# Memory roots on keys and values, one low part on VectorE, and the result scaled and sent by two engines

### What does this kernel compute?

```python
def rms_norm(x, g):
    xf = x.astype(jnp.float32)
    y = xf * lax.rsqrt(jnp.mean(xf * xf, axis=-1, keepdims=True) + NORM_EPS)
    return (y * g.astype(jnp.float32)).astype(x.dtype)

def memory_cross_attention(h, mem_h, w_q, w_kv, w_o):
    b, s, _ = h.shape
    m = mem_h.shape[1]
    q = (h @ w_q).reshape(b, s, XATTN_HEADS, XATTN_HEAD_DIM)
    kv = (mem_h @ w_kv).reshape(b, m, 2, XATTN_HEADS, XATTN_HEAD_DIM)
    k, v = kv[:, :, 0], kv[:, :, 1]
    sc = jnp.einsum("bqhd,bkhd->bhqk", q, k).astype(jnp.float32) * (XATTN_HEAD_DIM ** -0.5)
    pr = jax.nn.softmax(sc, axis=-1)
    o = jnp.einsum("bhqk,bkhd->bqhd", pr, v.astype(jnp.float32)).astype(h.dtype)
    return o.reshape(b, s, D_MODEL) @ w_o

x = x + 0.5 * swiglu(rms_norm(x, ffn1_norm_g), ...)
x = x + concat(ssd_mixer(...), diff_attention(...)) @ w_out      # from rms_norm(x, mix_norm_g)
m = rms_norm(mem, mem_norm_g)
x = x + memory_cross_attention(rms_norm(x, xattn_norm_g), m, w_q, w_kv, w_o)
x = x + 0.5 * swiglu(rms_norm(x, ffn2_norm_g), ...)
return rms_norm(x, final_norm_g)
```

### What does the change do?

- The memory is split into high and low parts after its gain alone, and the copy of the high part stands at q = 5, not 6. The sum of squares is asked of TensorE at q = 6, not 5, and two matmuls more give the same sums as a column per token (r_tok).
- GpSimd multiplies the keys by the roots after each key copy; the copy of the values takes the root of its token as scale.
- The low part of the piece ("o", 2) is made by VectorE, not by GpSimd.
- At the end ScalarE scales and sends the second half of the result; VectorE and SyncE keep the first.

```diff
@@ -72,7 +72,7 @@
 RAW = ["A0", "G0", "G1", "C0", "Z2"] * 2 + ["E0", "E1", "F0", "F1", "A0", "G0", "G1", "C0", "Z2"]
 RAW += [LATER[n % 12] for n in range(PIECES - len(RAW))]
 
-BY_POOL = [PIECE_OF["o", 2], PIECE_OF["o", 3], PIECE_OF["gu", 1]]
+BY_POOL = [PIECE_OF["o", 3], PIECE_OF["gu", 1]]
 HIGH = ["D0", "D1", "C1"] * 6
 HIGH += [("Z0", "D0", "D1", "C1")[n % 4] for n in range(PIECES - len(HIGH))]
 
@@ -219,7 +219,7 @@
     (memX,), _ = run(W0, ("memX", [P, KT, M], F32))
     (mem_l,), _ = run(W0, ("mem_l", [P, KT, M], F32R))
     (mem_sq, mem_h), _ = run(W0 + 16384, ("mem_sq", [P, KT, M], F32), ("mem_h", [P, KT, M], F32R))
-    (r_mem,), _ = run(CR0 + 18432, ("r_mem", [P, 2, M], F32))
+    (r_mem, r_tok), _ = run(CR0 + 18432, ("r_mem", [P, 2, M], F32), ("r_tok", [P, 3, 2], F32))
     (kmT, vm), _ = run(Z0, ("kmT", [P, KT, M], F32), ("vm", [P, 2, D], F32))
 
     (pr, att, aT), top = run(XH0, ("pr", [P, 2, 2, S], F32), ("att", [P, 2, S], F32), ("aT", [P, 2, KT, P], F32))
@@ -301,8 +301,8 @@
         sc_done, nm_done, exp_done, comb_done, at_tr, aT_done, pv_done = (sem(n) for n in (
             "sc_done", "nm_done", "exp_done", "comb_done", "at_tr", "aT_done", "pv_done"))
 
-        msq_done, msq_added, msum_done, mem_scaled, mem_hi, mem_lo, mkv_out = (sem(n) for n in (
-            "msq_done", "msq_added", "msum_done", "mem_scaled", "mem_hi", "mem_lo", "mkv_out"))
+        msq_done, msq_added, msum_done, mem_gained, mem_hi, mem_lo, mkv_out, keys_rooted = (sem(n) for n in (
+            "msq_done", "msq_added", "msum_done", "mem_gained", "mem_hi", "mem_lo", "mkv_out", "keys_rooted"))
 
 
         nsq_done, ninv_done, nroot_done = sem("nsq_done"), sem("ninv_done"), sem("nroot_done")
@@ -540,9 +540,8 @@
 
                     sp.wait_ge(xo_done, 2)
                     sp.dma_start(gfin[:], gfin_d).then_inc(s_first_mem_gfin, 16)
-            for n in range(2):
-                sp.wait_ge(res_done, n + 1)
-                sp.dma_start(out[:, n * HALF:(n + 1) * HALF], res[:, n * HALF:(n + 1) * HALF]).then_inc(s_out, 16)
+            sp.wait_ge(res_done, 1)
+            sp.dma_start(out[:, 0:HALF], res[:, 0:HALF]).then_inc(s_out, 16)
             sp.wait_ge(s_out, 32)
 
         @block.scalar
@@ -758,9 +757,6 @@
                     act.wait_ge(xs_tr, 1)
                     nc.scalar.activation(xs_n[:].rearrange("p h d -> p (h d)"), PS[:, 2], ACT.Copy).then_inc(xsn_done, 1)
                 else:
-                    if q == 6:
-                        act.wait_ge(rs_inv, 3)
-                        nc.scalar.activation(r_mem[:, 1], r_mem[:, 0], ACT.Sqrt).then_inc(rn_done, 1)
                     act.wait_ge(g_done, q + 1)
                     if q >= 3:
                         act.wait_ge(yo_done, q - 2)
@@ -773,7 +769,11 @@
                     act.wait_ge(v_proj, TC)
                     nc.scalar.activation(mem_sq[:], memX[:], ACT.Square).then_inc(msq_done, 1)
                 if q == 6:
-                    act.wait_ge(mem_scaled, 1)
+                    act.wait_ge(rs_inv, 3)
+                    nc.scalar.activation(r_tok[:, 2], r_tok[:, 1], ACT.Sqrt)
+                    nc.scalar.activation(r_mem[:, 1], r_mem[:, 0], ACT.Sqrt).then_inc(rn_done, 1)
+                if q == 5:
+                    act.wait_ge(mem_gained, 1)
                     nc.scalar.activation(mem_h[:], memX[:], ACT.Copy).then_inc(mem_hi, 1)
 
             def split(kind, n):
@@ -811,7 +811,7 @@
             def values_out(j):
                 used(act, "mv", 2 * j + 1)
                 for m in range(2):
-                    nc.scalar.activation(vm[:, m, j * HALF:(j + 1) * HALF], PS[:, 4 + 3 * m], ACT.Copy).then_inc(mkv_out, 1)
+                    nc.scalar.activation(vm[:, m, j * HALF:(j + 1) * HALF], PS[:, 4 + 3 * m], ACT.Copy, scale=r_tok[:, 2, m:m + 1]).then_inc(mkv_out, 1)
 
             split("mk", 0)
             exps(0)
@@ -948,6 +948,10 @@
                 cols = slice(n * HALF, (n + 1) * HALF)
                 nc.scalar.activation(sq_own[:, cols], flat(x2)[:, cols], ACT.Square, accum_out=rt[:, 0, 2 + n:3 + n]).then_inc(nsq_done, 1)
             norm_root(3)
+            act.wait_ge(nroot_done, 5)
+            nc.scalar.activation(res[:, HALF:D], res[:, HALF:D], ACT.Copy, scale=rt[:, 2, 2:3]).then_inc(nroot_done, 1)
+            act.wait_ge(nroot_done, 6)
+            nc.scalar.dma_start(out[:, HALF:D], res[:, HALF:D]).then_inc(s_out, 16)
 
         @block.gpsimd
         def _(pool):
@@ -1004,6 +1008,12 @@
                 last = nc.gpsimd.tensor_tensor(mem_l[:, k], memX[:, k], mem_h[:, k].bitcast(F32), ALU.subtract)
             last.then_inc(mem_lo, 1)
 
+
+            pool.wait_ge(rn_done, 3)
+            for n in range(AH):
+                pool.wait_ge(mkv_out, n + 1)
+                keys = kmT[:, 2 * n:2 * n + 2]
+                nc.gpsimd.tensor_tensor(keys, keys, r_mem[:, 1].unsqueeze(1).to_broadcast([P, 2, M]), ALU.mult).then_inc(keys_rooted, 1)
 
             for i in BY_POOL:
                 pool.wait_ge(weights_high, i + 1)
@@ -1273,13 +1283,16 @@
 
                 for u in range(2 * q + 1 if q else 0, min(2 * q + 3, 2 * TC)):
                     value_unit(u)
+                if q == 6:
+
+                    pe.wait_ge(msq_added, 1)
+                    mm(PS[:, 1, 0:M], ones, mem_sq[:, 0], start=True, stop=True)
+                    for m in range(2):
+                        last = mm(PS[:, 1, M + m:M + m + 1], mem_sq[:, 0, m * P:(m + 1) * P], cst[:, INV1024:INV1024 + 1], start=True, stop=True)
+                    last.then_inc(msum_done, 1)
                 ssd_chunk(q)
                 if q >= 2:
                     ssd_other(q - 1)
-                if q == 5:
-
-                    pe.wait_ge(msq_added, 1)
-                    mm(PS[:, 1, 0:M], ones, mem_sq[:, 0], start=True, stop=True).then_inc(msum_done, 1)
 
             pe.wait_ge(m_done, 1)
             for h in range(NH):
@@ -1416,7 +1429,7 @@
             def memory_scores(n):
 
                 pe.wait_ge(mqT_done, n + 1)
-                pe.wait_ge(mkv_out, AH)
+                pe.wait_ge(keys_rooted, AH)
                 for h in (2 * n, 2 * n + 1):
                     for k in range(2):
                         last = mm(PS[:, 5 + n, h % 2 * M:(h % 2 + 1) * M], qxT[:, 2 * h + k], kmT[:, 2 * h + k], start=k == 0, stop=k == 1)
@@ -2000,15 +2013,13 @@
 
                 if q == 4:
                     dve.wait_ge(msq_done, 1)
-                    own.mark(tt(memX[:], memX[:], par[:, G_MEM:G_MEM + KT].unsqueeze(2).to_broadcast([P, KT, M]), ALU.mult))
-                if q == 5:
+                    tt(memX[:], memX[:], par[:, G_MEM:G_MEM + KT].unsqueeze(2).to_broadcast([P, KT, M]), ALU.mult).then_inc(mem_gained, 1)
+                if q == 6:
                     dve.wait_ge(msum_done, 1)
+                    own.mark(ts(r_tok[:, 0], PS[:, 1, M:M + 2], EPS, None, ALU.add))
                     own.done(ts(r_mem[:, 0], PS[:, 1, 0:M], 1.0 / D, EPS, ALU.mult, ALU.add))
+                    nc.vector.reciprocal(r_tok[:, 1], r_tok[:, 0])
                     nc.vector.reciprocal(r_mem[:, 0], r_mem[:, 0]).then_inc(rs_inv, 1)
-                if q == 6:
-                    own.wait()
-                    dve.wait_ge(rn_done, 3)
-                    tt(memX[:], memX[:], r_mem[:, 1].unsqueeze(1).to_broadcast([P, KT, M]), ALU.mult).then_inc(mem_scaled, 1)
             def low_part(kind, n):
 
                 i = PIECE_OF[kind, n]
@@ -2162,6 +2173,7 @@
             for n in range(2):
                 dve.wait_ge(in_hi, n + 5)
                 tt(oT_l[:, part(n)], bank_tiles(2 + n), oT_h[:, part(n)].bitcast(F32), ALU.subtract).then_inc(in_lo, 1)
+            low_part("o", 2)
             used(dve, "o", 1)
             residual(0, flat(x2), 5, x3)
             low_part("gu", 0)
@@ -2214,8 +2226,7 @@
             own.done(tt(rt[:, 1, 3:4], rt[:, 0, 2:3], rt[:, 0, 3:4], ALU.add))
             mean_root(rt[:, 1, 3:4], rt[:, 1, 2:3], rt[:, 1, 2:3], D, ninv_done)
             dve.wait_ge(nroot_done, 5)
-            for n in range(2):
-                ts(res[:, cols(n)], res[:, cols(n)], rt[:, 2, 2:3], None, ALU.mult).then_inc(res_done, 1)
+            ts(res[:, cols(0)], res[:, cols(0)], rt[:, 2, 2:3], None, ALU.mult).then_inc(res_done, 1)
 
 
 def lay_out(inputs):
```

### What does the profiler show before the change?

How to read it: one execution, slowest core, us unless ns; L and a number is a source line. 1 busy time by engine, 2 the same in 40 slices (tenths; PEclk the granted TensorE clock), 3 DMA queues, 4 the chain that set the end, 5 groups by cost and what they waited for, 6 DMA issues and landing times.

```text
span 1082.2 us, 12989 instructions; the slowest of 8 cores (1078.9 to 1082.2 us)
## 1 busy us (share of the span) xinstructions
PE 1064.0 (98%) x5060; PEld 873.8 (81%) x5060; DVE 783.4 (72%) x1010; ACT 471.3 (44%) x622; POOL 68.6 (6%) x50
## 2 busy tenths in 40 slices
PE   7999999999999999999999999999999989999997
PEld 5888888888888888888888888787879969887886
DVE  5897788787787877665655762688664686868986
ACT  7543333333333333433543543014212465668774
POOL 0000000000000000000200221200100310033000
PEclk8999999999999999999999999999999999999999
DMA  8204465475376434687666643233111153999991
GB/s 253 79 1 156 175 199 181 146 248 168 126 249 188 140 117 146 193 263 234 189 190 204 190 141 118 79 117 117 50 49 40 56 179 117 313 352 334 346 344 60
DMA packets 60461, 185.22 MB, mean 171 GB/s; under 512 B 5232, under 2 KB 5488, under 8 KB 50288
## 3 DMA queue, kind: packets, MB, share of 16 engines
q1 hardware_dynamic: 60400, 184.39, 51.8%
HBM read 151.60 MB, written 32.24 MB: 170 GB/s over the span
## 4 chain that ended last, share of the span: by engine, by line
PE 94%; POOL 2%; DVE 2%; DMA 1%; ACT 1%; issue 0%; SPq 0%; DVEq 0%
PE PS L1106 12%; PE PS L1105 12%; PE PS L1104 12%; PE PS L1078 6%; PE PS L1080 6%; PE PS L1079 6%; PE PS L1334 5%; PE PS L1336 5%; PE PS L1335 5%; PE PS L1145 3%; PE PS L1147 3%; PE PS L1146 3%; PE PS L1044 1%; PE PS L1045 1%; PE PS L1046 1%; PE PS L1165 1%
## 5 line engine op out<-in xcount | busy, mean ns | idle before, releaser
L1612 DVE TENSOR_TENSOR sl<-sr,sh 128x1024 fp32r<-128x1024 f32 x77 | 94.9, 1236 | 59.9 <-ACT sh L608 59.5
L608 ACT ACTIVATE sh<-sr 128x1024 fp32r<-128x1024 f32 x77 | 81.2, 1060 | 101.9 <-DMA sr<-hid_ops 101.9
L1105 PE MATMUL PS<-tl_t,op_h 128*128 128x512 f32 x320 | 124.7, 390 | 0.0
L1104 PE MATMUL PS<-th_t,op_h 128*128 128x512 f32 x320 | 124.6, 389 | 0.0
L1078 PE MATMUL PS<-sh 128*128 128x512 f32 x308 | 119.8, 389 | 0.0
L1079 PE MATMUL PS<-sl,sh 128*128 128x512 f32 x308 | 119.8, 389 | 0.0
L1080 PE MATMUL PS<-sh,sl 128*128 128x512 f32 x308 | 119.8, 389 | 0.0
L1104 PE MATMUL PS<-XH,op_h 128*128 128x512 f32 x240 | 94.7, 394 | 0.0
L1105 PE MATMUL PS<-XL,op_h 128*128 128x512 f32 x240 | 94.6, 394 | 0.0
L639 ACT ACTIVATE u<-PS 128x512 f32<-128x512 f32 x57 | 34.1, 599 | 129.4 <-PE PS L1106 129.4
L1617 DVE TENSOR_TENSOR wgu_rest<-wgu_raw,op_h 128x512 fp32r<-128x512 f32 x80 | 55.0, 687 | 43.3 <-ACT op_h L626 43.2
(11 more groups left out here) (478 smaller groups left out, 2434.0 us busy)
## 6 DMA issues: line engine op xcount, KB each, us to landing
wgu_raw<-in_wgu SPq DMA_DIRECT2D x21, 1024.0 KB, 6.3
sr<-hid_ops SPq DMA_DIRECT2D x77, 256.0 KB, 3.5
hid_ops<-hs SPq DMA_DIRECT2D x10, 1792.0 KB, 9.9
raw_G<-in_w_tail SPq DMA_DIRECT2D x12, 1024.0 KB, 15.6
sr<-wd_sums SPq DMA_DIRECT2D x44, 256.0 KB, 3.0
raw_A<-in_w_tail SPq DMA_DIRECT2D x9, 1024.0 KB, 15.8
sr<-in_wd SPq DMA_DIRECT2D x33, 256.0 KB, 3.2
raw_E<-in_w_tail SPq DMA_DIRECT2D x8, 1024.0 KB, 15.7
```

What stands on the lines that cost most here:

```text
L608: nc.scalar.activation(step_high[n % 7][:], step_raw[n % 7][:], ACT.Copy).then_inc(gu_hi, 1)
L1104: mm(o, h[:, k], x_ops_h[j][:, k], start=k == 0 and j in (0, 1, 3), stop=False, skip_group_check=on)
L1105: mm(o, h[:, k], x_ops_l[j][:, k], start=False, stop=False, skip_group_check=on)
L1612: tt(step_rest[n % 7][:], step_raw[n % 7][:], step_high[n % 7][:].bitcast(F32), ALU.subtract).then_inc(gu_lo, 1)
```

### How fast was the old version?

| quantity | value |
|---|---|
| time, median of 3 runs (lowest to highest) | 1102.4 us (1084.4 to 1224.95) |
| profiled execution: its time / span of its slowest core | 1083.96 us / 1082.2 us |
| TensorE matmul busy | 1064.0 us, 98% |
| VectorE / ScalarE / GpSimd busy | 72% / 44% / 6% |
| chain that ended last, by engine | PE 94%, POOL 2%, DVE 2%, DMA 1%, ACT 1% |
| granted TensorE clock, the eight cores | 0.995 to 0.998 |

### Faster or slower?

About level: a run takes 0.21% less time than it did.

The changed kernel takes 0.9979 of the time of the kernel before (95% interval 0.9971 to 0.9986): medians 1082.19 us against 1084.11 us, 0.2% or about 2.3 us less. A second set of runs gave 0.9975 (0.9961 to 0.9990).

A forecast was written before the change was run, and what follows sets the result against it. TensorE, 98% of the span, was taken to set the end, so only its waits and the tail could be won: 2.2 + 1.0 + 0.3 = 3.5 us off a best time of 1084.4 us, about 1081 us, range 1076 to 1103.

The forecast's parts named there:

- the memory's splitting: Before the first attention probabilities: earlier low part, later sum of squares and VectorE freed of GpSimd, together about 2 to 2.5 us.
- the output weights: VectorE makes one low part in about 2.3 us, GpSimd's next starts earlier, so TensorE's 1.0 us wait goes.
- the tail: At the kernel's end, two scalings and two issues run side by side instead of in sequence, saving 0.2 to 0.5 us.
- VectorE's chain freed of GpSimd: Up to the first attention probabilities: low part of the first key weights and two slowed sums give about 2 us.
- The later question for the sum: Sum of squares asked one chunk later: removes its 1.0 us wait, with about 0.5 us saved after two small matmuls.
- the two added matmuls: Two small matmuls on TensorE with the sum of squares, said to give back about 0.5 us.
- the 2.1 us that TensorE waited for the low part: TensorE's wait for GpSimd's memory low part goes, as that ends before 860 us, not at 870.4 us.
- the keys' multiplication by the roots: GpSimd's roots on the keys, after the memory's splitting, were said to finish tens of us before use.
- its way to the other side: VectorE's new 2.3 us low part and GpSimd's key products delay the attention and output chains, ending near 1087 us.

### Why was the prediction right, and where it was off?

Forecast: about 1081 us, 3.5 us less than the best time before, 2.2 from the memory's splitting, 1.0 from the output weights and 0.3 from the tail. Measured: 1082.19 us, a ratio of 0.9979, about 2.3 us less. The direction and the largest term, VectorE's chain freed of GpSimd, were right. That the time came within 1.2 us of the forecast is partly luck, as a memory part that gave more than forecast hid terms that gave less and a clock that the forecast left out.

**The main cause: the memory's low part no longer runs on GpSimd beside VectorE's chain to the first attention head, and TensorE no longer waits for the sum of squares.** With the memory's part alone the kernel had the same ratio, 0.9979 (0.9967 to 0.9991), and a core ended 2.3 us earlier, of 2.7 to 2.8 us with the whole change. The forecast said 2 to 2.5 us; a core gains 2.81 us up to the first head. The later question for the sum gives 0.82 us (a wait of 0.96 us less about 0.15 us for the two added matmuls, which the forecast put at 0.5). The rest, about 2.0 us, is VectorE's: its low part of the first key weights takes 2.29 us for 3.24 and two sums (y_o) 0.69 us each for 1.38 and 1.03. When GpSimd was made to repeat its four subtractions there, with nobody waiting for them, 1.38 us was lost again, exactly what VectorE's three rows grew by. So the 2.1 us that TensorE waited for the low part, the longest of its waits in this stretch, was not the gain; the chain behind it was, as the forecast had it. The Trainium skill says, in "SBUF — State Buffer", "Who interferes with whom", that a VectorE instruction with two SBUF inputs contends with GpSimd's reads and one with at most one SBUF input does not; the traces agree: y_t, with one input from PSUM, takes 0.68 us either way, and the low part from two SBUF tensors 3.24 us beside GpSimd and 2.29 us without it. Not every such overlap cost VectorE that much: beside GpSimd's low part of the output weights, VectorE's two took 2.40 and 2.57 us, and the memory's multiplication by its gain, made while GpSimd summed the squares, took 2.29 us in both kernels.

**Lost again, in a step that the forecast had as safe.** It said that the keys' multiplication by the roots, on GpSimd, finishes long before use. It does, but the first of the four runs beside VectorE's multiplication of y_n by zn and slows it. From core 0 of the changed kernel:

```profile
877.48 1.57 POOL L1016 TENSOR_TENSOR kmT<-kmT,r_mem 128x512 f32<-128x512 f32 x1 [23.62 <-ACT kmT L809]
...
877.92 1.67 DVE L2064 TENSOR_TENSOR y_n<-y_n,zn 128x512 f32<-128x512 f32 x1
...
885.67 1.12 ACT L798 ACTIVATE pr<-PS,a_nm 128x1024 f32<-128x1024 f32 x1 [0.61 <-DVE a_nm L2035]
...
888.83 0.36 PE L1347 MATMUL PS<-mem_h,high_C 128*128 128x256 f32 x1 [0.21 <-ACT kmT L809]
```

The same product took 0.69 us before. The exponentials of the next head then wait 0.61 us, the keys' copy comes late, and TensorE is 0.45 us later at head 2. The kernel with the memory's part alone loses the same 0.45 us between heads 1 and 2, and the one with the other two parts alone loses nothing there. The chain from y_n to TensorE is read from the traces; no kernel moved the roots alone. It is the contention that the forecast named as its way to the other side, near 1087 us, but 0.45 us of it and not 6.

**The output weights: the step that missed.** The forecast said that the 1.0 us wait for GpSimd's low part of (o, 3) goes because GpSimd starts earlier. It became 1.2 us: GpSimd started 2.35 us earlier, but beside VectorE's new low part it took 9.13 us instead of 7.09, so its result was ready only 0.3 us earlier. With the output weights' piece and the tail changed alone the kernel took 0.9995 (0.9984 to 1.0006) of the time before. They give 0.45 us in the trace, these 0.3 us and about 0.15 us of one VectorE split that meets less of GpSimd's next piece (1.01 us for 1.19), and that offsets the loss at head 2.

**The tail: 0.3 us forecast, none measured.** From the last matmul to the end a core takes about 6.0 us with one engine or two: 5.9 to 6.0 us in the kernel before, 6.0 us with the memory's part alone, and 6.0 us with the output weights and the tail alone and with the whole change. The first issue comes 0.56 us after the root either way (1079.06 less 1078.50, and 1077.34 less 1076.78). The views of the DMA, in 40 slices of the last microseconds, before (1078 to 1083 us) and after (1076 to 1083 us):

```profile
GB/s 0 0 0 0 0 0 0 0 0 0 0 0 0 0 33 246 410 344 442 360 426 328 442 344 410 311 99 0 0 0 0 0 0 0 0 0 0 0 0 0
```

```profile
GB/s 0 0 0 0 0 0 0 0 0 0 0 0 152 421 410 386 375 375 374 374 129 0 0 0 0 0 0 0 0 0 0 0 0 0 0 0 0 0 0 0
```

Slices are 0.125 and 0.175 us: either way the bytes move for about 1.5 us and end 2.8 us after the root. So the issue of the second half was hidden behind the transfer of the first. That is a reading of the two traces; no kernel changed the tail alone.

**A term that the forecast lacked: TensorE's clock.** A core gains 2.8 us (median span of the undisturbed cores 1077.65 against 1080.45 us), the slowest of eight only about 2.3. In both kernels a core's granted clock now and then falls to half (1.2 GHz) near 870 us, after TensorE has stood. Before, the three falls seen (in 16 cores traced with the old memory code) began near 871 us, lasted some 3 us and lay in waits: head 0 started on time. In the changed kernel the two falls traced, on 16 cores, lasted about 7 us. Those two cores ended 2.9 us after the others, 0.5 to 0.6 us by a late transfer of the first key weights and 2.3 us by the fall. The late transfer had made TensorE's wait there 1.36 and 1.42 us, while it was 0.84 to 1.20 us on the 14 cores whose clock stayed full. Of the changed kernel's first twelve undisturbed executions the six with a core at 0.992 had a median of 1082.2 us, the six without 1080.6 us, which is near the 1081 us forecast. With less idle time for TensorE in front (a shorter VectorE chain, or seven idle products in the wait) 0 of 64 undisturbed cores had a clock of 0.993 or less, against 11 of 164 in the changed kernel; with more (GpSimd's work repeated, a wait of 1.9 us) five of eight cores fell and lost 2.3 us each. That points to the idle time. It isn't settled: three of those eight cores kept their clock behind the same wait, all 16 cores traced with the old memory code stood 2.1 us for the memory's low part and only three fell, and the kernel with the seven products has one undisturbed execution. With the memory's part alone 2 of 76 cores were at 0.993 or less. The Trainium skill says, in "TensorE: Matmul & The Clock Gate", "Part 1: The HAM clock gate", that "the default state is throttled, and activity releases the throttle"; falls behind idle time agree with it.

### What carries over to other kernels?

An operation off the critical path still costs: look at what it runs beside. Operations of VectorE on two SBUF tensors took anything from their usual time to about three times it beside GpSimd's, so the overlap has to be read from the trace. Moving GpSimd's work to where VectorE has slack can be worth more than the wait that the profile names, while giving VectorE a piece next to GpSimd's can leave GpSimd's wait as it was. Follow the chain behind the longest wait before booking it as gain, and when eight cores share one time, ask what the waits that remain do to the clock of the slowest. Splitting an issue over two queues won nothing here, where the first transfer kept the DMA engines busy at about 370 GB/s.

### What did the runs show that I had not expected?

- GpSimd is slowed too: its 4 x 128x512 subtraction took 9.13 us beside two of VectorE's low parts, 7.09 us beside less of VectorE's work and 5.96 us in another place; the memory's, of the same size, took 7.46 us before and 5.00 us after.
- VectorE beside GpSimd: 128x2048 from two SBUF tensors 3.24 us for 2.29; 128x512 up to 1.67 us for 0.69, and 2.16 us in one sum of both kernels, beside the sum of the squares; one input from PSUM unchanged at 0.68.
- Waits of 1.4 to 1.9 us on TensorE were followed, on seven of ten cores traced, by some 7 us at half clock and 2.3 us of loss; falls of some 3 us in the kernel before, with waits behind them, were free.
- In both traces of the changed kernel the core whose clock fell was the one whose first key weights landed latest, by 0.5 to 0.6 us; that the late transfer brought on the fall isn't shown.
